# Side slots of a weight ring: fetched in one run of six instead of two runs of three, in a two-layer decoder step

## What was changed

The numbers below count from `S_PROJ`. Before, the six side slots of every 18 were numbers 8, 9, 10 and 15, 16, 17; after, they are 12 to 17, from number 12 on, so 8 to 10 go to the ring and 12 to 14 to the side. The waits of the first run of side slots move with them, and some differ: the load over `hn_t` (number 15) waits for TensorE's turned rows (`hr_ps`) instead of for their landing in HBM; number 16 waits for the landing and also for the first membership matrix and the ranks; number 17 no longer waits for the landing of the first gather (`x_got`). From number 18 on, each load again follows the release of the slot 18 ahead of it, in both versions.

```diff
-SIDE_AT = [8, 9, 10, 15, 16, 17]
...
-        for n in range(90):
-            if n % 18 in SIDE_AT:
-                side[S_PROJ[L] + n] = RING + SIDE_AT.index(n % 18)
+        for n in range(RING, 90):
+            if n % 18 >= RING:
+                side[S_PROJ[L] + n] = n % 18
...
-        for s in range(RING, N_SLOTS):
+        for s in range(RING, 2 * RING):
             if s == RING + ROW_POS[5]:
                 sp.wait_ge(sem("rows_free"), 8)
+            load_slot(s)
+        for s in range(2 * RING, N_SLOTS):
             for L in range(2):
-                if s == S_PROJ[L] + SIDE_AT[0]:
+                if s == S_PROJ[L] + 12:
                     if L == 0:
                         sp.wait_ge(sem("key_free"), 8)
                     else:
                         sp.wait_ge(sem("g_sb"), FT)
                         sp.wait_ge(sem("vs_ps"), 1)
-                if s == S_PROJ[L] + SIDE_AT[3]:
+                if s == S_PROJ[L] + 15:
+                    sp.wait_ge(sem("hr_ps"), 2 * L + 2)
+                if s == S_PROJ[L] + 16:
                     sp.wait_ge(sem("hn_rows"), 48 * (L + 1))
-                if s == S_PROJ[L] + SIDE_AT[5]:
                     sp.wait_ge(sem(f"member{L}"), 1)
                     sp.wait_ge(sem("rank_ps"), 2 * L + 2)
-                    sp.wait_ge(sem(f"x_got{L}_0"), 16)
```

## What the kernel has to compute

```python
def _hier_moe(hn, w_rg, b_rg, w_re, b_re, w_gate, w_up, w_down):
    t = hn.reshape(-1, D_MODEL)                     # 288 tokens x 1024
    pg = jax.nn.softmax(t @ w_rg + b_rg, axis=-1)
    pg_top, g_idx = lax.top_k(pg, 1)                # one of 4 groups
    ...
    pe_top, e_idx = lax.top_k(pe, TOP_K_EXPERTS)    # two of its 8 experts
    ...
    h1 = jnp.einsum('td,edf->tef', t, w_gate)       # 32 experts, 1024 x 256 each
    h2 = jnp.einsum('td,edf->tef', t, w_up)
    a = jax.nn.silu(h1) * h2 * gates[:, :, None].astype(t.dtype)
    y = jnp.einsum('tef,efd->td', a, w_down)
```

## Where the time went without the edit

| | |
|---|---|
| median of 3 runs | 1117.55 us (1114.36 to 1120.44) |
| the profiled execution, and its span | 1120.44 us, 1118.8 us |
| PE busy; DMA mean rate over the span | 93%; 274 GB/s |
| first layer, 220 to 400 us: DMA share of the 16 engines, rate | 1.00 to 1.02, 418 to 422 GB/s |
| second layer, 840 to 1020 us: the same | 1.01 to 1.02, 419 to 423 GB/s |
| PE waiting for stream transfers, L1535, 150 to 460 us | 9.1 + 5.6 us |
| PE waiting for stream transfers, L1535, 760 us to the end | 9.8 + 9.0 us |
| first gather of the second layer: issue, and the next load behind it | 810.01 us, 815.12 us |

### Profiler output for the unedited kernel

How to read it: one execution, slowest core, us unless ns; L and a number is a source line. 1 busy time by engine, 2 the same in 40 slices (tenths; PEclk the granted TensorE clock), 3 DMA queues, 4 the chain that set the end, 5 groups by cost and what they waited for, 6 DMA issues and landing times.

```text
span 1118.8 us, 13602 instructions
## 1 busy us (share of the span) xinstructions
PE 1035.5 (93%) x5168; PEld 645.3 (58%) x5168; DVE 368.1 (33%) x941; ACT 190.5 (17%) x393; POOL 124.1 (11%) x170
## 2 busy tenths in 40 slices
PE   7999999999988879999999999999999999778793
PEld 5766666444433326777777777777654444323372
DVE  4556225322212104632245444220432222111154
ACT  2122213111111112221112110001211111111121
POOL 2443001111111110000000000000111111010101
PEclk9999998999999999999999999999979999999897
DMA  9947985999999979743343333345579999998601
GB/s 361 367 140 223 386 339 192 374 420 421 421 421 422 422 274 352 311 143 113 115 148 113 113 113 112 110 141 226 192 272 418 421 421 420 421 422 353 232 31 42
DMA packets 61475, 305.99 MB, mean 274 GB/s; under 512 B 13762, under 2 KB 21154, under 8 KB 29538
## 3 DMA queue, kind: packets, MB, share of 16 engines
q1 hardware_dynamic: 44064, 273.46, 61.4%
q0 software_dynamic: 14656, 25.72, 7.0%
q10 hardware_dynamic: 2690, 5.93, 1.4%
HBM read 308.10 MB, written 21.08 MB: 294 GB/s over the span
## 4 chain that ended last, share of the span: by engine, by line
PE 62%; DMA 21%; issue 7%; DVE 3%; POOLq 3%; POOL 2%; ACT 1%; SPq 0%; DVEq 0%; ACTq 0%
PE ps L1683 17%; PE ps L1535 11%; DMA ring_sb<-stream 10%; PE ps L1731 8%; DMA scr_sb<-stream 8%; PE ps L1544 5%; PE ps L1616 3%; PE ps L1445 3%; PE ps L1487 2%; POOLq L485 2%; PE ps L1521 2%; PE ps L1634 1%; PE ps L1632 1%; POOL ring_sb L486 1%; PE ps L1706 1%
## 5 line engine op out<-in xcount | busy, mean ns | idle before, releaser
L1683 PE MATMUL ps<-hn_sb,ring_sb 128*128 128x288 f32 x768 | 195.0, 409 | 0.0
L1535 PE MATMUL ps<-ring_sb,scr_sb 128*64 128x512 f32 x624 | 161.6, 607 | 17.9 <-DMA ring_sb<-stream 14.6
L1683 PEld LDWEIGHTS ps<-hn_sb,ring_sb 128*128 128x128 f32 x768 | 142.7, 190 | 37.2 <-DVE hn_sb L748 0.3
L1535 PEld LDWEIGHTS ps<-ring_sb,scr_sb 128*64 128x64 f32 x624 | 51.8, 140 | 121.3 <-issue 121.3
L1535 PE MATMUL ps<-scr_sb 128*64 128x512 f32 x320 | 110.9, 618 | 10.3 <-DMA scr_sb<-stream 10.3
L1544 PE MATMUL ps<-ring_sb,scr_sb 128*64 128x512 f32 x432 | 101.0, 606 | 1.1 <-ACT scr_sb L646 0.9
L1049 DVE SCALAR_TENSOR_TENSOR scr_sb<-ps,scr_sb 128x256 f32<-128x256 f32 x32 | 15.5, 484 | 252.5 <-ACT scr_sb L642 252.5
L1731 PE MATMUL ps<-scr_sb,ring_sb 128*128 128x288 f32 x384 | 95.3, 408 | 0.0
L1731 PEld LDWEIGHTS ps<-scr_sb,ring_sb 128*128 128x128 f32 x384 | 72.2, 190 | 19.3
L1616 PE MATMUL ps<-scr_sb,ring_sb 128*128 128x288 f32 x256 | 64.4, 407 | 0.0
L1137 DVE TENSOR_TENSOR scr_sb<-ps,std_rstd_sb 128x288 f32<-128x288 f32 x48 | 21.7, 453 | 124.4 <-PE ps L1683 124.4
(11 more groups left out here) (276 smaller groups left out, 1213.3 us busy)
## 6 DMA issues: line engine op xcount, KB each, us to landing
ring_sb<-stream SPq DMA_DIRECT2D x188, 1024.0 KB, 18.7
scr_sb<-stream SPq DMA_DIRECT2D x50, 1024.0 KB, 24.8
hn_sb<-stream SPq DMA_DIRECT2D x10, 1024.0 KB, 27.3
ring_sb<-row_pages POOLq DMA_DIRECT2D x64, 128.0 KB, 5.1
scr_sb<-key_pages SPq DMA_DIRECT2D x24, 192.0 KB, 9.0
ring_sb<-key_pages SPq DMA_DIRECT2D x24, 192.0 KB, 5.8
scr_sb<-y_rows POOLq DMA_DIRECT2D x8, 512.0 KB, 5.8
hn_rows<-scr_sb ACTq DMA_DIRECT2D x4, 512.0 KB, 3.1
```

What stands on the lines that cost most here:

```text
L1535: last = mm(ps[64 * a:64 * a + 64, 2 + b, :], xT[:, k, 64 * a:64 * a + 64], slot(a + 2 * (k // 4))[:, (k % 4) * 512:(k % 4) * 512 + 512], ...
L1683: last = mm(bank((i + 1) % 4, T), ring(s, (i % 2) * D + k * P, P), hn_t[:, k, :], start=(k == 0), stop=(k == KD - 1))
```

## On the chip

Slower: a run takes 1.3% more time than it did.

The changed kernel took 1132.69 us (median of 4 runs, 1126.98 to 1135.36) against 1116.05 us before (4 runs): a ratio of 1.0134, with a 95% interval of 1.0112 to 1.0155, or 15 us (the two medians alone lie 16.6 us apart). The profiled execution took 1129.97 us, with a span of 1128.3 us. Totals hardly moved (PE busy 1035.5 us before, 1037.9 after; the same 305.99 MB), so most of the time went into waits.

What follows compares the result with a forecast made beforehand. The prediction took the DMA engines to set each stage's end, a fixed time after the first pair's first release; 3.65 us of gather delay in each of two layers gave 1117.55 + 7.3, about 1125 us, range 1117 to 1134.

Steps and rivals of the forecast that it cites:

- A stage ends a fixed time after the first pair has released its slots, so fetching more ahead of it gains nothing.: Both expert stages: DMA engines run full from the first release to the last weights, so earlier fetched weights save nothing.
- The gather, among full queues, takes 8.0 us to land instead of 4.35, twice.: First gather in two layers: landing in 8.0 us instead of 4.35 delays first pair and stage by 3.65 us each.
- The 4.35 us: First layer before: time from the gather's issue at 188.53 us until the queue went on at 192.88, taken as its landing.
- 7.3 us: Predicted loss over two layers, 3.65 us each, from the slower landing of the gather.
- A late landing of the rows could add a little.: Write of the rows during routing: it was in by 181.53, 7 us before the gather; no size was given.
- the sum: The forecast's addition: 1117.55 us plus 7.3 us for the gather in two layers, about 1125 us.

## Review

### Why the direction was right and the size too small

The forecast was 1125 us, 7.5 us more; the change cost 15 us (ratio 1.0134). The main cause is that the loads of side slots, issued during the routing, hold up the two small transfers on the path to the first expert pair: the write of the token rows to HBM, which landed 13.1 us after its issue instead of 4.3, and in the first layer the first gather, whose reader started 8.01 us after its issue instead of 4.77. With both kept clear of that traffic by two waits, and the slots still in the changed order, the loss fell from 15 to 4.1 us.

- *A stage ends a fixed time after the first pair has released its slots, so fetching more ahead of it gains nothing.* This held for the change: 206.9 us from the end of the first pair's matmuls to the stage's last gate and up matmuls in both kernels, and after the change the DMA engines stood all but empty from 201 us until the release sent out the next load at 209.98. It holds only while the loads ahead of the release are done. With all six side loads held back until the first gather had landed, the first pair ran at its old time and the kernel still took 16.9 us more, as seven loads stood in the queue at the release (216.7 us instead of 206.9).
- *The gather, among full queues, takes 8.0 us to land instead of 4.35, twice.* The 4.35 us were misread: the load that they end with (192.88 us) waited for TensorE, while the one that is held until the gather has landed went out 3.42 us after the gather's issue, hidden in a grouped row of the trace. TensorE itself was ready for the gathered rows only after 4.77 us, and in the second layer after 5.53, so a later landing cost only what went beyond that. After the change the reader started 8.01 us after the issue in the first layer, a loss of 3.24 us, and 5.91 in the second, a loss of 0.38. Instead of 7.3 us the two layers gave 3.6. That the first layer met 8.0 so closely was luck, as 8.0 was the median of all transfers on these rows. Why the second gather landed sooner was not tested; the next stream load was issued 1.13 us behind the gather in the first layer and 2.15 us behind it in the second. Holding only the last two side loads until the gather had landed brought it to 3.49 us, and the kernel to 1125.16 us.
- *A late landing of the rows could add a little.* This is the term that was mis-sized. The rows had been in 7 us before the gather, but the landing slipped by 8.8 us, and the gather's issue by 3.73 us in the first layer and 2.96 in the second, 6.7 together: the larger part of the loss, where the sum had nothing for it. The last two side loads, expected near 186 us, wait for the same landing and came at 189.79. Holding the first four side loads until the rows had landed put the gather back at its old place in the first layer, but then it stood among six loads, and its reader started 8.22 us after the issue; the kernel took 1125.28 us. Mending either one alone leaves 9 to 11 us of loss, as the other delay then takes its place; mending both brought 1119.03 us.
- *TensorE's clock was not in the sum.* Before, the granted clock was 1.00 (2.4 GHz) when the first layer's first pair ran, 7.09 us for 32 matmuls. After, the clock stood at 0.50 (1.2 GHz) for most of the pair, and the same matmuls took 8.98 us; the steps from the transposes to them took 0.91 us more. That is 2.8 us in the first layer. In the second layer the pair ran slowly before as well (8.93 us), so nothing was added. The wait for the gather is not shown to be the reason: the clock had fallen near 187 to 188 us in both kernels, before that wait, and with both waits added TensorE waited only 0.50 us, as before the change, and the pair still took 9.75 us at 0.50.

So the first layer lost 3.73 + 3.24 + 0.91 + 1.89 = 9.77 us by its parts, 9.71 at the stage's end, and the second 3.4 by its parts and 3.76 at its end: 13.5 of the 15 us. The rest is within the scatter between executions (1126.98 to 1135.36 us after). With both waits the loss in the trace, 4.8 us in the first layer (a start 2.15 us later and 2.66 us more for the pair), is again the clock; the gather did not hold TensorE up there. What the clock costs was read from the traces; no run changed it by itself.

The rows did not merely get a smaller share of the rate. By queue (q1 carries the stream, q10 the rows; packets, MB, share of the 16 engines), after the change, first for 176.6 to 180.6 us, then for 180.6 to 189.8 us:

```profile
q1 hardware_dynamic: 195, 1.47, 100.6%
```

```profile
q1 hardware_dynamic: 343, 2.42, 62.6%
q10 hardware_dynamic: 336, 1.18, 31.4%
```

For some 4 us after the issue at 176.69 nothing of the rows moved; then their 1.18 MB moved beside twice as much of the stream, until both had drained near 189.2 us. With the four side loads held back until the rows had landed, the landing took 4.3 us, so the loads issued ahead are what delayed it. The Trainium skill, page "DMA: Bandwidth & Descriptors", section "Queues, rings and completion order", says that the engines take turns between queues packet by packet; by that alone an estimate, from 1.18 MB at half of the 421 GB/s that the trace shows, is some 6 us, and the trace shows 13.1. The same section says that a transfer's semaphore increment lands only after every earlier write of that DMA engine, in whatever queue; no run here shows that rule at work, as the rows' own last packets moved after 188 us and the landing was seen at 189.79.

On the clock, the Trainium skill, page "TensorE: Matmul & The Clock Gate", section "Part 1: The HAM clock gate", says that it is set by how busy TensorE has been recently. The trace agrees so far: after the change the clock fell to 0.50 near 187 us, just behind an idle stretch of TensorE (1.64 us, up to 185.57), and was 1.00 again at 208 us, while the first pair's matmuls ran. Why it was back by 196 us in the kernel before and only by 204 us with both waits added, after the same work, stays open.

### What to carry to other kernels

When a bulk stream limits a stage, look for the small transfers on the path to its first release, and keep the stream's prefetch out of their way: a load that comes earlier than needed gains nothing and can hold up a gather that everything waits for. But the prefetch has to be done before that release too; with a pause of the queue around each small transfer the kernel here came within 4.1 us of its old time, while putting all the loads behind both made the stages some 10 us longer from the first pair's end on. In the trace, look for the small transfer's issue, its reader's start and the stream's rate between the two.

### What the runs showed of the hardware

A write of 1.18 MB on one engine's queue took 13.1 us to be seen as landed beside 5 MB on another queue, and 4.3 us without: for its first 4 us nothing of it moved, and then it got a third of the engines' time. A gather for up to 128 rows was seen as landed after 3.4 us with the engines almost idle, and its reader started 8.2 us after its issue among six loads. The first layer's 32 matmuls of the first pair took 7.09 us with the granted clock at 1.00, and 8.98 to 9.75 where it stood at 0.50 when they began, also in the kernel in which TensorE had not waited for the gather.
